# The output projection's operand turned by transposing DMAs into four tiles, in a hybrid decoder layer on eight cores

## The chip, the cores and the metric

The kernel runs on the eight cores of one Trainium2 chip. Each core computes one of the eight sequences of the batch, and no data goes from core to core. The time is the device time of the slowest core, in microseconds (us). A core has TensorE (PE, matmuls), VectorE (DVE), ScalarE (ACT), GpSimd (POOL), SyncE (SP, which here only issues DMAs) and 16 DMA engines. Matmuls write to PSUM, eight banks of 128 partitions x 2 KB.

## The reference

Each core computes, for its sequence of 4096 tokens and width 1024:

```python
h = rmsnorm(x, pre_norm_mix) * (1.0 + sc1) + sh1
z = h @ w_in                                    # (S, 2208)
cq, ckv, kpe, rq, rk, rv, rg = split(z)
y_mla = rmsnorm(mla_group(cq, ckv, kpe, positions, ...), mla_out_norm)   # 8 heads, causal softmax attention, width 512
y_ret = retention_group(rq, rk, rv, rg, positions, ret_gn_gain)          # 4 heads, width 512
mix = concatenate([y_mla, y_ret], axis=-1) @ w_out                       # (S, 1024)
x = x + g1 * rmsnorm(mix, post_norm_mix)
h = rmsnorm(x, pre_norm_ffn) * (1.0 + sc2) + sh2
f = (silu(h @ w_gate) * (h @ w_up)) @ w_down                             # d_ff 2816
x = x + g2 * rmsnorm(f, post_norm_ffn)
```

The product with `w_out` contracts over the 1024 columns of `[y_mla, y_ret]`. PE wants the contracted index on the partitions, and the rows of y have tokens there, so each block of y has to be turned first.

## The kernel before

The sequence is cut into 8 superblocks of 512 tokens and 32 blocks `tb` of 128. The program has a projection part, eight attention stages `s` (one per superblock of queries) and a feed-forward part (again by superblocks `sb`). The retention output of each block is parked in DRAM (`yg`), and the attention output of a superblock, four blocks side by side in the tile `Y0`, is parked in DRAM too (`ym`), except that of the last stage.

**Attention.** A stage consists of items. In stages 5 to 7 an item `n` is `S` (scores into a pair of banks, two Q,KT matmuls, in diagonal blocks some more), `E` (one exponential on ACT over 128x1024, into a `PT` tile) and `PV` (eight V,PT matmuls into the head's accumulator). `PV` stands two items behind `S` (LOOK = 2), and the scores have two pairs of banks in turn, so `S(n)` waits for `E(n-2)`. Stages 5, 6 and 7 have 90, 106 and 122 items.

**Output projection.** `outproj(first, last)` (L454) lists the steps of its blocks. Of block tb: `OL` loads yg (SP), `OY` scales it by the inverse norm of the attention output into the one tile `ygb` (DVE), `O1` turns the block: eight 128x128 transposes on PE into one bank, four of `Y` (superblock tile `Y1`, loaded by `YL`, or `Y0` for the last superblock) and four of `ygb`, and a DVE copy of the bank into `yT[tb % 2]`. `O2` for each half of the output columns is eight matmuls Wo,yT into a bank; it is cut into two chunks of four, `H` and `O2` in the order. DVE copies the bank to `mo` and takes its statistics, `OQ` and `OR` make the scale, `OM` applies it (DVE), `OA` adds it to x in `ox` (POOL), `OX` stores x1. `mo` is one tile: the copy of a block waits for `OA` of the block before. Blocks 0 to 7 are filled into stage 5, 8 to 15 into stage 6, 16 to 27 into stage 7, and 28 to 31 into the first superblock of the feed-forward part. In attention these steps may use banks 6 and 7 only.

**The order.** One list of steps, in plan order, serves all engines; each engine walks it and picks its own. `attend` (L469) spreads the fill of a stage over its items: after item i it adds steps until the sum of their costs (`COST`: O2 1.73 for a half, 0.865 for a chunk, O1 and P2T 0.45, queries 3.9 in all) reaches total x (i + 1) / (items - 1). Then `turns` (L334) moves every step of an engine by the offsets of the tables `MOVED`: place in the list of that engine's movable steps plus the offset, sorted. An offset of -38 is 38 places forward in time, and `S` and `PV` are a place each.

**Feed-forward.** `GU` of superblock sb and column group jj is 16 matmuls of 128x512 into two banks; ACT makes silu of one (`sgt`), DVE the product `h1T`, and then `D` multiplies by w_down. `prepare` normalises x1 again, and for superblock 0 `P2T` turns it on PE, for the others a transposing DMA does (`P2X`, L2091). Weights are loaded by POOL's queue over the spent K and V tiles (`FL`), as the heads of stage 7 end.

Of the kernel before, what the change touches and what calls it, by code (L numbers as in the profile page):

```python
# [8 lines left out]
BF16 = mybir.dt.bfloat16  # L9
# [4 lines left out]
T = 4096  # L14
D = 1024
NB = 8
# [20 lines left out]
def bcast(v, dims):  # L37
# [17 lines left out]
        "QA": (0, -6, 8, 2, -8, -12, -4, -8),  # L55
        "QB": (0, -6, 8, 0, -8, -12, -2, -4),
        "QN": (1, 1, 1, 1, -6, -6, -6, -5, 6, 4, 5, 5, 0, 0, 0, 0, -4, 0, 0, 0, -8, -8, -8, -8, 6, 6, 6, 4, 0, 0, 7, 5),
        "V": (-5, 0, 2, 3, -6, -6, -6, -6, 0, 1, 3, 4, -2, -2, 2, 4, 2, 1, 1, 1, -38, -38, -38, -36, -26, -28, -26, -24, 4, 5, 3, 3),
        "AC": (4, 0, 7, 6, 4, 0, 0, 0),
        "K": (-6, -6, -4, 0, -6, -6, -6, -6, 10, 10, 8, 8, 4, 2, 2, 0, -5, 1, 1, 1, -36, -36, -36, -34, -26, -24, -24, -22, 2, 1, 2, 3),  # L60
# [8 lines left out]
            9, 8, 8, 7, 6, 5, 4, 4, 3, 2, 1, 0, 0, 0, 0, 1, 2, -1, -2, -3, -2, -2, -2, -2, -2, -3, -2, -1, -1, -1, -2, -2, -2, -2, -2, 0, 0, 0, 0, 0, -1, 0, 0, 0, 0, 0, 0, 0, 0, -1,  # L69
            0, 0, 0, 0, 0, 0, 0, 0, -1, 0, 0, 0, 0, 0, 0, 0, 0, -1, 0, 0, 0, 0, 0, 0, 0, 0, 0, 0, 0, 0, 0, 0, 0, 0, 0, 0, 0, 0, 0, 0, 0, 0, 0, 0, 0, 0, 0, 0, 0, 0, 0, 0, 0, 1, 1, 2,  # L70
            2, 0, 0, 0, 0, -1, -1, -2, -2, -2, -2, -1, -1, 0, 0, 1, 0, 1, 0, 1, 1, 1, 0, 1, 1, 1, 1, 1, 1, 2, 1, 2, 1, 2, 1, 2, 1, 2, 2, 2, 2, 3, 2, 3, 2, 2, 2, 3, 2, 3, 3, 3, 3, 3,
            3, 4, 3, 3, 3, 4, 3, 4, 3, 4, 4, 4, 4, 4, 4, 4, 4, 4, 4, 5, 4, 5, 5, 5, 5, 5, 5, 5, 5, 5, 5, 6, 5, 6, 5, 6, 6, 6, 5, 6, 6, 6, 6, 6, 6, 7, 6, 7, 7, 8, 8, 9, 9, 7, 7, 7, 7,
            6, 6, 6, 5, 6, 5, 6, 6, 6, 6, 6, 6, 6, 5, 6, 5, 7, 6, 6, 5, 6, 6, 5, 5, 5, 5, 5, 5, 5, 6, 6, 5, 5, 5, 6, 5, 6, 5, 6, 5, 5, 5, 4, 4, 3, 4, 3, 5, 5, 5, 5, 5, 4, 4, 4, 4, 4,
            4, 5, 5, 4, 4, 3, 3, 3, 3, 3, 3, 3, 3, 3, 2, 3, 2, 2, 3, 2, 2, 2, 2, 2, 1, 2, 1, 2, 1, 2, 1, 2, 2, 2, 1, 2, 1, 2, 1, 2, 1, 2, 1, 1, 1, 2, 1, 2, 1, 2, 2, 3, 2, 1, 1, 0,
            1),
# [8 lines left out]
            6, 5, 4, 4, 3, 2, 1, 0, 0, 0, 0, 1, 2, -1, -2, -3, -2, -2, -2, -2, -2, -1, -1, 0, -1, -1, -1, -2, -1, -2, 0, 0, 0, 0, 0, 0, -1, 0, 0, 0, 0, 0, 0, 0, 0, -1, 0, 0, 0, 0, 0,  # L84
            0, 0, 0, -1, 0, 0, 0, 0, 0, 0, 0, 0, -1, 0, 0, 0, 0, 0, 0, 0, 0, 0, 0, 0, 0, 0, 0, 0, 0, 0, 0, 0, 0, 0, 0, 0, 0, 0, 0, 0, 0, 0, 0, 0, 0, 0, 0, 0, 1, 1, 2, 2, 0, 0, 0, 0,
            -1, -1, -2, -1, -1, -1, -1, -1, 0, 0, 1, 0, 1, 0, 1, 1, 1, 0, 1, 1, 1, 1, 1, 1, 2, 1, 2, 1, 2, 1, 2, 1, 2, 2, 2, 2, 3, 2, 3, 2, 2, 2, 3, 2, 3, 3, 3, 3, 3, 3, 4, 3, 3, 3,
            4, 3, 4, 3, 4, 4, 4, 4, 4, 4, 4, 4, 4, 4, 5, 4, 5, 5, 5, 5, 5, 5, 5, 5, 5, 5, 6, 5, 6, 5, 6, 6, 6, 5, 6, 6, 6, 6, 6, 6, 7, 6, 7, 7, 8, 8, 9, 9, 7, 7, 7, 7, 6, 6, 6, 5, 6,
            5, 6, 6, 6, 6, 6, 6, 6, 5, 6, 5, 7, 6, 6, 5, 6, 6, 5, 5, 5, 5, 5, 5, 5, 6, 6, 5, 5, 5, 6, 5, 6, 5, 6, 5, 5, 5, 4, 4, 3, 4, 3, 5, 5, 5, 5, 5, 4, 4, 4, 4, 4, 4, 5, 5, 4, 4,
# [101 lines left out]
    },  # L190
    "sp": {
        "CG": (1,),
        "CS": (1, 5, -5, -2, -4, 0, 0, -3),
        "X": (3, 3, 0, 0, -6, -6, -3, -1, -11, -6, 1, 1, -7, -6, 1, 1, -12, -11, 0, 1, -5, -4, 0, 0, -8, -4, -1, 0),
        "CF": (-4,),
        "CW": (-2,),
# [2062 lines left out]
```

## Time and profile before

| | |
|---|---|
| median of 3 runs | 1965.95 us (1962.86 to 1969.9) |
| the profiled execution | 1963.4 us |
| its span, slowest core (core 5) | 1961.8 us |
| spans of the eight cores | 1944.3 to 1961.8 us |
| granted TensorE clock, eight cores | 0.988 to 0.993 of full speed |
| busy on core 5 | PE 94%, PE weight loads 49%, ACT 46%, DVE 44%, POOL 27% |
| DMA | 199.01 MB, mean 101 GB/s |

The span runs from the first to the last instruction of a core. Times in the rows below are in us from its start, for core 5, the slowest; "mean ns" is of one instruction. Consecutive matmuls overlap in the pipeline, so the time that one takes from the stream is the distance of starts and not its duration. An idle time in square brackets stands ahead of its instruction and names what ended it. The output projection is in the rows from 685 to 1075 us.

### The profile page before, as it was taken

What the parts mean: (1) busy time and instruction counts of PE and PEld (TensorE: products, weight loads), DVE (VectorE), ACT (ScalarE), POOL (GpSimd) and SP (SyncE); (2) the same over time, 40 slices, a digit from 0 to 9 for tenths busy, and PEclk for the clock granted to TensorE, in tenths of its full rate; (3) what the DMA queues carried; (4) which work ended last, traced back from release to release, by engine and by line L of the source; (5) the groups of instructions that cost most, each with busy time, mean ns of one, the idle gap of its engine ahead of it and who ended that gap; (6) DMA issues with size and microseconds to landing.
All of it is one profiled execution on the core that took longest, in us unless ns stands there. A gap on an engine that the chain in (4) does not pass through costs nothing.

```text
span 1961.8 us, 40963 instructions; the slowest of 8 cores (1944.3 to 1961.8 us)
## 1 busy us (share of the span) xinstructions
PE 1837.9 (94%) x13520; PEld 968.4 (49%) x13520; DVE 869.1 (44%) x1942; ACT 906.4 (46%) x1496; POOL 539.0 (27%) x875
## 2 busy tenths in 40 slices
PE   1779889999999899999999999999999999999998
PEld 1344555556565455565554444444444444444443
DVE  4477666786655656555456232122222212122121
ACT  2536477677777688888881221121212212121111
POOL 3264443433423233334333130201102020110202
PEclk9889999999999899999999999999999999999999
DMA  9876543231111633645889650131303112130202
GB/s 213 197 161 144 132 108 91 68 80 53 51 55 50 176 114 129 172 136 159 190 184 175 126 172 0 65 86 39 112 1 123 28 70 81 44 108 1 87 1 75
DMA packets 120113, 199.01 MB, mean 101 GB/s; under 512 B 38248, under 2 KB 69608, under 8 KB 119912
## 3 DMA queue, kind: packets, MB, share of 16 engines
q1 hardware_dynamic: 89384, 163.05, 26.7%
q0 software_dynamic: 30528, 33.36, 11.7%
q8 instruction: 117, 1.92, 0.4%
q14 instruction: 84, 0.69, 0.1%
HBM read 167.67 MB, written 50.53 MB: 111 GB/s over the span
## 4 chain that ended last, share of the span: by engine, by line
PE 84%; DMA 5%; ACT 3%; issue 2%; DVE 2%; SPq 1%; POOL 1%; another core or an unknown queue 0%; POOLq 0%; ACTq 0%; DVEq 0%
PE bank L883 83%; DMA W<-w 2%; PE bank L886 2%; ACT PT L1153 2%; SPq L1890 1%; ACT PS L1153 1%; DMA wof<-wout 1%; DMA cqT<-cqT_scr 1%; DMA xt<-x 1%; DVE rs L1340 0%; DVE KT L1351 0%; POOL qp L1695 0%; DMA kpT_scr<-kpT 0%; POOL lst L1695 0%
## 5 line engine op out<-in xcount | busy, mean ns | idle before, releaser
L883 PE MATMUL bank<-Q,KT 96*128 96x512 bf16 (+3 forms) x1152 | 355.3, 362 | 23.9 <-ACT PS L1153 15.7
L1153 ACT ACTIVATE PT<-bank 128x1024 bf16<-128x1024 f32 x318 | 309.4, 1022 | 59.3 <-PE bank L883 57.8
L1153 ACT ACTIVATE sgt<-bank 128x512 bf16<-128x512 f32 x176 | 105.2, 598 | 469.7 <-PE bank L883 469.7
L883 PE MATMUL bank<-Wd,h1T 128*128 128x512 bf16 x1408 | 305.2, 379 | 0.0
L1340 DVE TENSOR_TENSOR h1T<-bank,sgt 128x512 bf16<-128x512 f32 x176 | 121.6, 691 | 398.8 <-PE bank L883 394.3
L883 PE MATMUL bank<-W,hT 128*128 128x512 bf16 (+2 forms) x1280 | 274.9, 355 | 24.3 <-DMA W<-w 8.1
L1153 ACT ACTIVATE PS<-bank 128x512 bf16<-128x512 f32 x420 | 236.0, 599 | 83.7 <-PE bank L883 81.9
L883 PE MATMUL bank<-h2Ta,KT 128*128 128x512 bf16 x1024 | 222.6, 379 | 0.0
L883 PE MATMUL bank<-h2Tb,KT 128*128 128x512 bf16 x1024 | 221.7, 379 | 0.0
L883 PEld LDWEIGHTS bank<-Wd,h1T 128*128 128x128 bf16 x1408 | 137.7, 98 | 166.2
L883 PEld LDWEIGHTS bank<-W,hT 128*128 128x128 bf16 x1280 | 114.2, 99 | 110.9 <-issue 31.0
L1348 DVE SCALAR_TENSOR_TENSOR tt<-bank,dst,G2b 128x512 f32<-128x512 f32 x64 | 45.1, 746 | 268.7 <-POOL dst L1695 268.7
L1153 ACT ACTIVATE junk<-bank 128x512 bf16<-128x512 f32 x64 | 38.2, 597 | 269.0 <-PE bank L883 269.0
L1695 POOL TENSOR_TENSOR dst<-dst 128x1 f32<-128x1 f32 x32 | 6.2, 193 | 562.8 <-ACT junk L1153 562.8
L883 PEld LDWEIGHTS bank<-h2Tb,KT 128*128 128x128 bf16 x1024 | 100.2, 98 | 120.8
L883 PEld LDWEIGHTS bank<-h2Ta,KT 128*128 128x128 bf16 x1024 | 100.0, 98 | 119.9
L883 PEld LDWEIGHTS bank<-V,PT 128*128 128x128 bf16 x2544 | 118.1, 97 | 68.5 <-issue 1.1
L883 PEld LDWEIGHTS bank<-Q,KT 96*128 96x128 bf16 x1152 | 100.8, 98 | 98.3 <-issue 43.2
L883 PE MATMUL bank<-V,PT 128*128 128x65 bf16 x2544 | 128.7, 193 | 0.0
L883 PE MATMUL bank<-Wo,yT 128*128 128x512 bf16 x512 | 128.6, 379 | 0.1
L883 PEld LDWEIGHTS bank<-V,PS 128*128 128x128 bf16 x1680 | 100.1, 97 | 52.4 <-issue 2.3
L883 PE MATMUL bank<-V,PS 128*128 128x65 bf16 x1680 | 119.2, 193 | 0.6 <-ACT PS L1153 0.5
(190 smaller groups left out, 2240.7 us busy)
## 6 DMA issues: line engine op xcount, KB each, us to landing
xr<-x_scr SPq DMA_DIRECT2D x64, 512.0 KB, 3.9
ox<-x SPq DMA_DIRECT2D x32, 512.0 KB, 4.1
x_scr<-ox SPq DMA_DIRECT2D x32, 512.0 KB, 3.9
out<-xr SPq DMA_DIRECT2D x32, 512.0 KB, 2.9
xt<-x SPq DMA_DIRECT2D x28, 512.0 KB, 4.5
yg_scr<-yn SPq DMA_DIRECT2D x32, 256.0 KB, 2.1
wadb<-w_ada POOLq DMA_DIRECT2D x8, 1024.0 KB, 11.6
yg<-yg_scr SPq DMA_DIRECT2D x32, 256.0 KB, 3.8
```

The costliest lines, as they stand in the source:

```text
L883: return pe.matmul(out, lhsT=l, rhs=r, start=first, stop=final, **kw)
L886: return pe.transpose(out=out, in_=src, identity=K.identb)
L1153: return act.activation(out=out, in_=src, func=func, **kw)
L1340: return dve.tensor_tensor(out=out, in0=p, in1=q, op=op)
L1348: return dve.scalar_tensor_tensor(out=out, in0=p, scalar=s, in1=q, op0=op0, op1=op1)
L1695: return pool.tensor_tensor(out=out, in0=p, in1=q, op=op)
L1890: return sp.dma_start(out=out, in_=src).then_inc(K.sem(sem), 16)
```

## The change

A block is no longer turned on PE. `O1` goes, with its DVE copy, and so does the superblock load `YL`. SP issues two transposing DMAs for each block, into one of four tiles `yT` (before: two): `YA` turns the attention half, straight from DRAM (`ym`) or from `Y0` for the last superblock, `YB` turns `ygb`. `O2` waits on PE for both (32 counts of the tile's semaphore). `OY` of the next block, on DVE, waits for both too, before it writes `ygb` again. `YA` is listed two blocks ahead, `YB` one block ahead of its `O2`. The tables of offsets are changed for all engines: the order of the output projection's steps, of `GU(0, 0)` and of `P2T` moves with them. The diff, with the parts of the tables that matter (each second list of a name is the new one; the first three lines are the end of the new S table, stages 6 and 7; the lines under the old GU list are the end of the new H table, whose last 56 entries are the first chunks of blocks 0 to 27, two a block):

```diff
...
+            7, 7, 6, 7, 7, 6, 7, 7, 6, 7, 7, 6, 7, 6, 6, 7, 6, 6, 6, 5, 5, 5, 5, 5, 6, 5, 6, 6, 6, 6, 7, 6, 7, 7, 7, 7, 8, 8, 9, 9, 10, 8, 7, 8, 8, 8, 8, 8, 8, 8, 8, 8, 8, 8, 7, 8,
+            8, 8, 8, 7, 8, 8, 8, 8, 8, 8, 7, 8, 8, 8, 8, 7, 8, 8, 8, 8, 8, 8, 8, 8, 8, 8, 8, 7, 8, 8, 8, 8, 7, 8, 8, 8, 8, 8, 8, 7, 7, 8, 7, 8, 7, 8, 8, 8, 8, 8, 8, 8, 8, 8, 8, 8, 7,
+            8, 8, 7, 7, 6, 6, 6, 6, 6, 6, 6, 6, 6, 7, 6, 7, 6, 7, 7, 7, 7, 7, 7, 8, 8, 8, 8, 8, 7, 8, 8, 8, 8, 7, 7, 7, 6, 6, 5, 5, 4, 4, 3, 2, 1, 1, 1, 2),
...
-        "O1": (5, 0, 0, 0, 0, 0, 0, 0, 3, -4, -6, -10, -14, -16, -20, -24, -36, -28, -28, -24, -22, -24, -20, -18, -12, -10, -8, -6, 4, 3, 2, 1),
-        "O2": (3, 0, 0, 0, 0, 0, 0, 0, 0, 0, 0, 0, 0, 0, 0, 0, 0, -2, -4, -6, -6, -10, -10, -12, -14, -16, -16, -20, -20, -22, -24, -26, -28, -28, -26, -28, -22, -22, -22, -26,
-            -20, -20, -20, -22, -14, -18, -16, -20, -10, -12, -6, -6, -6, -6, -6, -6, 4, 3, 2, 2, 2, 1, 0, 0),
-        "P2T": (-6, -6, -6, -2),
-        "GU": (-4, -2, -2, -4, -4, -5, -3, -2, -3, 0, 0, 0, 0, 0, 0, 0, 0, 0, 0, 0, 0, 0, 0, 0, 0, 0, 0, 0, 0, 0, 0, 0, 0, 0, 0, 0, 0, 0, 0, 0, 0, 0, 0, 0),
+            -10, -12, -12, -16, -21, -22, -24, -24, -28, -32, -36, -38, -38, -38, -38, -38, 2, -2, -2, -2, -4, -4, -6, -6, -6, -8, -8, -10, -10, -10, -12, -12, -4, -8, -12, -16, -18,
+            -22, -26, -30, -32, -36, -38, -38, -38, -38, -38, -38, -38, -32, -34, -36, -38, -38, -38, -38, -38, -38, -38, -38, -38, -38, -38, -38, -36, -38, -38, -38, -28, -30, -32,
+            -34),
+        "O2": (0, -2, -2, -4, -4, -4, -6, -6, -8, -8, -8, -10, -10, -12, -12, -12, -6, -10, -14, -18, -20, -24, -28, -32, -34, -38, -38, -38, -38, -38, -38, -38, -34, -34, -36,
+            -36, -38, -38, -38, -38, -38, -38, -38, -38, -38, -38, -38, -38, -36, -38, -38, -38, -30, -30, -32, -34, 3, 2, 0, 0, 0, 0, 0, 0),
+        "P2T": (-34, -36, -34, -30),
+        "GU": (-32, -1, 0, -1, -2, -2, 0, 0, 0, 0, 0, 0, 0, 0, 0, 0, 0, 0, 0, 0, 0, 0, 0, 0, 0, 0, 0, 0, 0, 0, 0, 0, 0, 0, 0, 0, 0, 0, 0, 0, 0, 0, 0, 0),
...
-        "GU": (-1, 0, 0, 0, 0, 0, 0, 0, 0, 0, 0, 0, 0, 0, 0, 0, 0, 0, 1, 1, 2, 2, 1, 1, 2, 2, 4, 3, 2, 1, 0, 0, 0, 0, 0, 0, 0, 0, 0, 0, 0, 0, 0, 0),
+        "GU": (-15, 0, 0, 0, 0, 0, 0, 0, 0, 0, 0, 0, 0, 0, 0, 0, 0, 0, 0, 1, 1, 2, 1, 1, 2, 2, 4, 3, 2, 1, 0, 0, 0, 0, 0, 0, 0, 0, 0, 0, 0, 0, 0, 0),
...
-        "OY": (-8, -1, -2, -1, -3, -2, -2, -2, -12, -2, -3, -2, -2, -3, -3, -3, -8, -5, -4, -3, -3, -1, -2, -2, -3, -2, -2, -2, 3, 2, -1, -1),
+        "OY": (-8, -1, -5, -7, -11, -14, -15, -16, -27, -25, -25, -24, -22, -16, -15, -16, -22, -19, -19, -18, -18, -18, -13, -17, -19, -18, -17, -17, 2, 1, -4, -8),
...
-        "YL": (-8, 0, -3, 0, 0, 1, 1),
+        "YA": (-39, -39, -9, -12, -2, -1, 0, 0, -8, -4, -2, -2, 1, 0, 0, 0, -7, -2, 1, 1, 1, 0, 0, 1, 2, 0, -1, -2, 2, 2, 0, -4),
+        "YB": (4, 2, -1, -3, -6, -7, -6, -4, -9, -8, -8, -8, -5, -6, -6, -4, -8, -6, -5, -5, -5, -6, -5, -6, -7, -8, -8, -5, 4, 2, -1, -3),
...
@@ -453,15 +452,12 @@
 def outproj(first, last):
-    out = ([("YL", first)] if first < NB - 1 else []) + [("OL", first * 4), ("OL", first * 4 + 1), ("OY", first * 4), ("O1", first * 4)]
+    out = [("OL", first * 4), ("OL", first * 4 + 1), ("YA", first * 4), ("YA", first * 4 + 1), ("OY", first * 4), ("YB", first * 4)]
     for tb in range(first * 4, last * 4 + 4):
         more = tb < last * 4 + 3
-        s = (tb + 1) // 4
-        turn = more and tb % 4 == 3
-        out += [("OK", tb)] + ([("YL", s)] if turn and s < NB - 1 else []) + [("O2", tb, 0)]
-        out += [("OL", tb + 2)] if tb + 2 < last * 4 + 4 else []
-        out += [("OY", tb + 1)] if more else []
-        out += [("O2", tb, 1)] + ([("O1", tb + 1)] if more else [])
+        out += [("OK", tb)] + ([("YA", tb + 2), ("OL", tb + 2)] if tb + 2 < last * 4 + 4 else []) + [("O2", tb, 0)]
+        out += [("OY", tb + 1), ("YB", tb + 1)] if more else []
+        out += [("O2", tb, 1)]
         out += [("OQ", tb), ("OR", tb), ("OM", tb), ("OA", tb), ("OX", tb)]
     return out
         self.y0 = t("Y0", 2048, BF16, 129024)
-        self.y1 = t("Y1", 2048, BF16, 133120)
-        self.yT = [t(f"yT{i}", 1024, BF16, o + 20480 + 2048 * i) for i in range(2)]
+        self.yT = [t(f"yT{i}", 1024, BF16, (o + 20480 + 2048 * i) if i < 2 else 133120 + 2048 * (i - 2)) for i in range(4)]
         self.ygb = t("ygb", 512, BF16, o + 34816)
@@ -1085,29 +1080,14 @@
                         x = mm(K.ps[K.b(*acc)][:, j * 65:(j + 1) * 65], pt[:, p0:p0 + 128], K.v[kb // 4][:, vo:vo + 65], fresh, kb == 4 * s + j, skip_group_check=True)
                         fresh = False
             x.then_inc(K.sem("pv"), 1)
-        elif kind == "O1":
-            tb = a[0]
-            s, j = tb // 4, tb % 4
-            ym = K.y0 if s == NB - 1 else K.y1
-            if j == 0:
-                if s == NB - 1:
-                    pe.wait_ge(*K.gone("A", s, 7))
-                else:
-                    pe.wait_ge(K.sem("ym_in"), 16 * (s + 1))
-            pe.wait_ge(*K.got("yb", tb))
-            for c in range(4):
-                tr(pb[:, c * 128:(c + 1) * 128], ym[:, j * 512 + c * 128:j * 512 + (c + 1) * 128])
-            for c in range(4):
-                x = tr(pb[:, (4 + c) * 128:(5 + c) * 128], K.ygb[:, c * 128:(c + 1) * 128])
-            x.then_inc(*K.tell_full(*name))
         elif kind == "O2":
             tb, hf = a
             if hf == 0 and not rest:
-                pe.wait_ge(*K.gone("O1", tb))
+                pe.wait_ge(K.sem(f"yT_in{tb % 4}"), 32 * (tb // 4 + 1))
                 if tb == 0:
                     pe.wait_ge(*K.got("wos", 15))
             for c in part:
-                x = mm(ps, K.yT[tb % 2][:, c * 128:(c + 1) * 128], K.wo[:, c * D + hf * 512:c * D + (hf + 1) * 512], c == 0, c == 7)
+                x = mm(ps, K.yT[tb % 4][:, c * 128:(c + 1) * 128], K.wo[:, c * D + hf * 512:c * D + (hf + 1) * 512], c == 0, c == 7)
             if not half:
                 x.then_inc(*K.tell_full(*name))
         elif kind == "P2T":
@@ -1606,14 +1586,8 @@
             if tb % 4 == 0:
                 dve.wait_ge(*K.got("osv", tb // 4))
             if tb:
-                dve.wait_ge(*K.full("O1", tb - 1))
+                dve.wait_ge(K.sem(f"yT_in{(tb - 1) % 4}"), 32 * ((tb - 1) // 4 + 1))
             ts(K.ygb, K.yg[tb % 2], K.sv[tb // 4][:, tb % 4:tb % 4 + 1], ALU.mult).then_inc(K.sem("yb"), 1)
-        elif kind == "O1":
-            tb = a[0]
-            dve.wait_ge(*K.full(*name))
-            if tb >= 2:
-                dve.wait_ge(*K.full("O2", tb - 2, 1))
-            cp(K.yT[tb % 2], pb).then_inc(*K.tell_gone(*name))
         elif kind == "O2":
             tb, hf = a
             dve.wait_ge(*K.full(*name))
@@ -2006,16 +1980,35 @@
             sp.wait_ge(*K.gone("A", s, 6))
             sp.wait_ge(*K.gone("A", s, 7))
             go(dr["ym"][s], K.y0, "ym_out")
-        elif kind == "YL":
-            s = a[0]
-            if s < NB - 1:
-                sp.wait_ge(K.sem("ym_out"), 16 * (s + 1))
-                if s == 0:
-                    sp.wait_ge(K.sem("yg_out0"), 256)
-                    sp.wait_ge(K.sem("yg_out1"), 256)
-                else:
-                    sp.wait_ge(*K.full("O1", s * 4 - 1))
-                go(K.y1, dr["ym"][s], "ym_in")
+        elif kind == "YA":
+            tb = a[0]
+            b, j = tb // 4, tb % 4
+            if tb < 2:
+                sp.wait_ge(*K.got("xn", 31))
+            elif tb < 4:
+                sp.wait_ge(K.sem("yg_out0"), 256)
+                sp.wait_ge(K.sem("yg_out1"), 256)
+            else:
+                sp.wait_ge(*K.full("O2", tb - 4, 1))
+            if b < NB - 1:
+                sp.wait_ge(K.sem("ym_out"), 16 * (b + 1))
+                rows = dr["ym"][b][:, j * 512:(j + 1) * 512]
+            else:
+                sp.wait_ge(*K.gone("A", b, 6))
+                sp.wait_ge(*K.gone("A", b, 7))
+                rows = K.y0[:, j * 512:(j + 1) * 512]
+            sp.dma_start_transpose(out=K.yT[tb % 4][:, 0:512].rearrange("p (c n) -> p c n", c=4), in_=rows).then_inc(K.sem(f"yT_in{tb % 4}"), 16)
+        elif kind == "YB":
+            tb = a[0]
+            sp.wait_ge(*K.got("yb", tb))
+            if tb < 2:
+                sp.wait_ge(*K.got("xn", 31))
+            elif tb < 4:
+                sp.wait_ge(K.sem("yg_out0"), 256)
+                sp.wait_ge(K.sem("yg_out1"), 256)
+            else:
+                sp.wait_ge(*K.full("O2", tb - 4, 1))
+            sp.dma_start_transpose(out=K.yT[tb % 4][:, 512:1024].rearrange("p (c n) -> p c n", c=4), in_=K.ygb).then_inc(K.sem(f"yT_in{tb % 4}"), 16)
         elif kind == "WL":
             i = a[0]
             if i < 2:
@@ -2092,7 +2085,7 @@
             sb, j = a
             sp.wait_ge(*K.got("pxn", sb, j))
             if sb == 1:
-                sp.wait_ge(*K.full("O1", 31))
+                sp.wait_ge(*K.full("O2", 31, 1))
             else:
                 sp.wait_ge(*K.full("GU", "u", sb - 2, NJ - 1))
             sp.dma_start_transpose(out=K.h2T[sb % 2].rearrange("p (c n) -> p c n", c=8)[:, :, j * 128:(j + 1) * 128],
```

## Rows read from the trace of the kernel before

**Rows 1.** The page: busy us, share of the span, instructions.
```profile
PE 1837.9 (94%) x13520; PEld 968.4 (49%) x13520; DVE 869.1 (44%) x1942; ACT 906.4 (46%) x1496; POOL 539.0 (27%) x875
```

**Rows 2.** Windows: length, busy us (instructions) of PE, PEld, DVE, ACT, POOL; clock, DMA, GB/s.
```profile
685.00:1022.00 337.00, 330.10 (x3799) 199.49 (x3798) 193.83 (x367) 290.91 (x305) 121.10 (x136) 1.00 0.57 154
...
1042.27:1075.32 33.05, 33.03 (x177) 15.79 (x176) 22.00 (x37) 2.99 (x5) 9.34 (x11) 1.00 1.02 194
```

**Rows 3.** Waits of ACT, 685 to 1022: us in total, times, longest.
```profile
ACT PT L1153 <- PE bank L883: 44.7, 109, 2.4
```

**Rows 4.** Timeline of PE, 926 to 934: start, us, line, operation, operands.
```profile
926.91 1.02 PE L883 MATMUL bank<-Wo,yT 128*128 128x512 bf16 x4
927.77 0.60 PE L883 MATMUL bank<-Q,KT 96*128 96x512 bf16 x2
...
929.12 1.02 PE L883 MATMUL bank<-Wo,yT 128*128 128x512 bf16 x4
...
930.43 0.60 PE L883 MATMUL bank<-Q,KT 96*128 96x512 bf16 x2
...
933.88 0.38 PE L883 MATMUL bank<-Q,KT 96*128 96x512 bf16 x1
```

**Rows 5.** Timeline of ACT, 745 to 750.
```profile
745.61 3.85 ACT L1153 ACTIVATE PT<-bank 128x1024 bf16<-128x1024 f32 x4 [0.40 <-PE bank L883]
```

**Rows 6.** Groups by line: operands, shapes, count; busy us, mean ns; idle before.
```profile
L1351 DVE COPY yT<-bank 128x1024 bf16<-128x1024 bf16 x32 | 22.0, 689 | 2.5 <-DVE bst L1625 1.7 <-PE bank L886 0.8
...
L886 PE MATMUL bank<-identb,ygb 128*128 128x128 bf16 x128 | 12.4, 219 | 0.0
```

**Rows 7.** Timeline of PE in the feed-forward part.
```profile
1042.27 0.39 PE L886 MATMUL bank<-identb,Y 128*128 128x128 bf16 x4
...
1042.72 3.62 PE L883 MATMUL bank<-h2Ta,KT 128*128 128x512 bf16 x16
1046.17 3.62 PE L883 MATMUL bank<-Wo,yT 128*128 128x512 bf16 x16
...
1071.87 3.62 PE L883 MATMUL bank<-Wo,yT 128*128 128x512 bf16 x16
```

**Rows 8.** Timeline of PE, 745 to 748, a slot with the transposes.
```profile
745.53 0.60 PE L883 MATMUL bank<-Q,KT 96*128 96x512 bf16 x2
...
746.21 0.39 PE L886 MATMUL bank<-identb,Y 128*128 128x128 bf16 x4
...
746.77 0.59 PE L883 MATMUL bank<-Q,KT 96*128 96x512 bf16 x2
...
747.69 0.59 PE L883 MATMUL bank<-Q,KT 96*128 96x512 bf16 x2
```

**Rows 9.** Timeline of PE, 916 to 919, the same slots empty.
```profile
916.44 0.60 PE L883 MATMUL bank<-Q,KT 96*128 96x512 bf16 x2
...
917.68 0.59 PE L883 MATMUL bank<-Q,KT 96*128 96x512 bf16 x2 [0.40 <-ACT PT L1153]
...
918.59 0.59 PE L883 MATMUL bank<-Q,KT 96*128 96x512 bf16 x2
```

**Rows 10.** Timeline of DVE in the feed-forward part.
```profile
1039.70 0.47 DVE L1344 TENSOR_SCALAR ygb<-yg,sv 128x512 bf16<-128x512 f32 x1
...
1058.26 0.69 DVE L1351 COPY mo<-bank 128x512 f32<-128x512 f32 x1 [2.45 <-POOL ox L1695]
...
1067.03 0.69 DVE L1351 COPY mo<-bank 128x512 f32<-128x512 f32 x1 [0.62 <-POOL ox L1695]
```

**Rows 11.** Instructions on tile xn2b: issue ns and landing us, min/median/max.
```profile
L2098 SPq DMA_TRANSPOSE h2Tb<-xn2b x16: 1217/1221/1700, 1108.2 to 1754.8; - x16
...
DMA to landing us min/median/max: 3.0/3.2/5.9
```

**Rows 12.** DMA issues, 1032 to 1078: count, KB each, median us to landing.
```profile
yg<-yg_scr SPq DMA_DIRECT2D x2, 256.0 KB, 8.8
```

## What the change does to the time: the prediction

> **What bounds the kernel now.** I read the page's busy times first: PE is busy 94% of the span, DVE and ACT under half [rows 1]. That says PE, but it averages over stages. The change touches the blocks of the output projection alone, from 685 us (attention stages 5 to 7) to 1075 us (first feed-forward block), so the stretches come next. In the attention part PE shows 330.1 of 337 us busy, ACT 290.9, DVE 193.8; in the feed-forward part PE is busy 33.03 of 33.05 us, and the DMA engines are full (share 1.02) [rows 2]. Third, ACT's waits in the attention part: its exponentials wait for PE 44.7 us in 109 pieces [rows 3]; 290.9 + 44.7 = 335.6 is the stretch. So attention lasts as long as ACT's work and what ACT waits for PE; a PE instruction is worth only what it adds to those waits. In the feed-forward part PE alone sets the time.
>
> The timeline shows how the two interlock. An item is a score product (Q,KT x2), eight V,PT and one exponential; between items stand chunks of four Wo,yT matmuls. From chunk to chunk with two items between is 2.21 us (926.91 to 929.12), all PE: 0.86 for the chunk (926.91 to 927.77) and 0.67 for each item [rows 4]. ACT takes 3.85 us for four exponentials, 0.96 each [rows 5]. Without a chunk PE can't go on at 0.67: the scores have two places, so a product waits for the exponential two items back, and after a slot of 0.67 come slots of 1.24 and 0.92 us.
>
> **The change part by part.**
>
> *Transposes off PE.* 32 groups of eight go, 128 transposes of ygb [rows 6] and as many of Y. A group takes 0.45 us from its start to the next instruction (1042.27 to 1042.72) [rows 7]. 32 x 0.45 = 14.4 us of PE work. What of it is on the path differs by place.
>
> Four groups (blocks 28 to 31) stand in the feed-forward part between matmuls without a gap: 4 x 0.45 = 1.8 us gained.
>
> Twenty-eight (12.6 us) stand in attention, mostly in the second slot after a chunk. That slot is 1.24 us long (745.53 to 746.77), the next 0.92 (to 747.69) [rows 8]. The same two slots also occur with nothing in them: 916.44 to 917.68 is 1.24, with PE waiting 0.40 for the exponential, and to 918.59 is 0.91 [rows 9]. So the slot is as long without the transposes, and at an unchanged order 0 of 12.6 us is gained. The cover is the exponential; without it, as where a group stands right behind a chunk (929.12 to 930.43 is 1.31, not 0.86 [rows 4]), a group costs its 0.45. Of the 28 I found one such.
>
> *The new order.* What can be gained in attention is the long interval that each group now makes. From chunk to chunk an interval of n items costs, over ACT's 0.96 an item: n = 2: 2.21 - 1.92 = 0.29; n = 3: 0.67 + 1.24 + 1.53 = 3.44 (930.43 to 933.88 [rows 4]) - 2.88 = 0.56; n = 4: 0.67 + 1.24 + 0.92 + 1.53 = 4.36 - 3.84 = 0.52. Now 28 blocks x 4 = 112 chunks make about 28 long intervals (one per block) and 84 of two: 28 x 0.52 + 84 x 0.29 = 38.9 of the 44.7 us; the rest are query projections and irregular places. With all 112 pairs it would be 32.5, a gain of 6.4. For what the new order makes of it I read the tables of the diff. They move chunks of stage 7 and late stage 6 by -38 places and scores by 6 to 8, nearly one shift for all, so the spacing stays the planner's: its fill in stage 7 costs 12 blocks x 3.46 + 4 x 0.45 = 43.3 over 121 items, and a chunk of 0.865 comes every 2.42 items; in stage 6, with 31.6 over 105, every 2.9. Only where the shift grows (stage 5, where 2.4 are pressed to 2.2, and the first 20 chunks of stage 6) do pairs arise. That is 5 long intervals in stage 5, 12 in stage 6, 20 of 48 in stage 7: 37 x 0.56 + 75 x 0.29 = 42.5, a loss of 3.6. Against it, the present order has irregular places (three times a chunk of eight, six single items) that may go, worth up to 3 by the same sums. I take 0, near the middle, with -6.4 and +4 as the ends.
>
> *Copies off DVE.* 32 x 689 ns = 22.0 us [rows 6] leave an engine busy 194 of 337 us that PE does not wait for: 0. But the chain of DVE and POOL that empties a block, from one mo copy to the next block's (1058.26 to 1067.03), lasts 8.77 us [rows 10], and four pairs take 8.84. Where pairs stand in a row it just keeps up; head evacuations in it may cost some tenths a block: 0 to +3, I take 0.
>
> *Transposing DMAs.* 64 of 128x512 come, seven loads of Y go. The trace has transposing DMAs of 128x1024 only, which landed 3.0 to 5.9 us after issue, median 3.2; their issue takes SP 1.22 us [rows 11]. A half may cost the whole 1.22 or half of it: 39 to 78 us of SP in 400 us; I take 1.22. None with its source in DRAM is shown; the nearest row is the 256 KB load of yg, median 8.8 us where the DMA engines are full [rows 12]. Behind a waiting YA or YB in SP's queue stand loads and stores of x and loads of yg. A block lasts 11 us in attention (three pairs and one four), the first half is issued two blocks ahead and the second one ahead: even 1.2 + 8.8 is hidden, so 0.
>
> A page speaks against this exchange. The Trainium skill, VectorE: DVE Perf Modes, "The three transpose paths", gives 390 ns for a 128x128 transpose on TensorE and 1309 ns through the DMA crossbar, and its rules advise TensorE when PSUM will do. The trace has neither rate: eight on PE took 0.45 us, eight in one DMA landed after 3.2. By the page's 390 ns the exchange would take 32 x 8 x 0.39 = 100 us from PE.
>
> *New waits.* DVE's scaling of block tb waits for YB(tb-1) to land, as ygb is one tile; behind it on DVE stand mo copies, head evacuations and h1T products, which PE's banks wait for. In attention a block is 11 us long: 0. P2X(1) now waits for the last O2, long before it is wanted: 0. GU(0,0) and the four P2T come 30 to 36 places earlier, into a tail of attention that ACT bounds: PE's 3.45 us (1042.72 to 1046.17 [rows 7]) make an interval of 2 x 0.67 + 3.45 = 4.79 where they and two items apart take 1.92 + 3.45 = 5.37, 0.6 gained; but ACT's first sgt, with its table switch, comes into that tail too and can cost up to the 4.79 - 1.92 = 2.9 that ACT idles there. -0.6 to +2.9; before has such a place already, so 0.
>
> Sum: -1.8 on the profiled execution's 1963.4 us (1.6 of it outside the span of 1961.8), 1961.6. The median of the runs is 1965.95, 2.5 above that execution; the same step from there gives 1964.2.
>
> **The rivals.** *Pairs everywhere*: -6.4 - 1.8 = -8.2, 1957.8. For it: the stretch has some 300 exponentials [rows 2] for 112 chunks, so pairs would leave 75 items over. Against: the one shift of stage 7. Its far end is that PE never idles more than now, -14.4, 1951.6; only chunks smaller than four would do that.
>
> *The second half lands late in the feed-forward part (the other side).* The DMA engines are full there and 256 KB took 8.8 us. The scaling of block 28 ended at 1040.2 [rows 10]. If YB lands 9 us after issue, O2 of 28 can start at about 1050, against 1045.7 (1046.17 less one group): 4.3 late. Each next block follows by 0.5 + 0.3 + 9 = 9.8, where PE came round every (1071.87 - 1046.17) / 3 = 8.6 [rows 7]: 3 x 1.2 more. PE stands 7.9 us: +6.1 net, 1972.1; h1T, held on DVE by the same wait, adds to it. It decides from a landing of some 5 us on. Against it: no transposing DMA took over 5.9, and the diff puts the scaling of blocks 30 and 31 earlier.
>
> *Nothing changes*: the 1.8 us go into stalls of the same size, 1966.
>
> **How the numbers follow.** About 0.3%, 5.9 us, is what a measurement of this kernel can tell from no change. Forecast, with the last rival that hardly differs: 0.45. Pairs everywhere or better: 0.33. Late landing, or the worse ends of order and tail together (+4 + 2.9 + 3 - 1.8): 0.22. Faster by over 0.3% is below 1960.1, which is the pairs case, 0.33; slower is above 1971.9, 0.20, as part of the last case stays under it; within, 0.47. The range 1955 to 1974 leaves out the far end of the pairs case and that of the late landing, one in ten each. The forecast's own range is 1960 to 1970.
>
> **What would show it.** Right: intervals of two items still 2.21 us and longer ones 3.44 and 4.36 with nothing in their slots; PE's busy time down by less than 14, its waits for exponentials up by nearly 12; ACT's waits in attention still about 45; no gap on PE ahead of Wo,yT after 1040. Wrong: ACT's waits near 38 (the order), or PE idle until a yT DMA, or DVE's scaling waiting for one.

## The result, and the profile after

The kernel after takes 1998.95 us (median of 6 runs, 1992.91 to 2144.38), the kernel before beside it 1969.57 (1962.86 to 1973.78): ratio 1.0149, 95% interval 1.0123 to 1.0174. The change costs 29 us where I forecast a gain of 1.8; the time lies outside the range. In some executions the cores of one die run at a lower clock; ratios leave these out, and "mean core" below is the mean span of all cores of the dies that ran undisturbed: 1987.8 us after, 1955.6 to 1957.3 before in three groups of runs. It is steadier than the slowest core (standard errors 0.3 to 1.6 us).

All rows of after are of core 3, the slowest of the profiled execution (2000.41 us, span 1998.9). Its page, the line that answers to [rows 1], and the DMA packets (before: 120113 packets, 38248 of them under 512 B):

```profile
PE 1846.2 (92%) x13264; PEld 963.0 (48%) x13264; DVE 855.1 (43%) x1910; ACT 908.6 (45%) x1496; POOL 537.8 (27%) x875
...
DMA packets 153921, 203.72 MB, mean 102 GB/s; under 512 B 72952, under 2 KB 104312, under 8 KB 153720
```

PE has 256 instructions fewer and is busy 8 us longer than on the core of [rows 1]. Most of that, 6.5 us, lies before 200 us, far ahead of the changed steps, where its granted clock is 0.76 to 0.79 from 50 us on (before: 0.86 to 1.00). The timeline of PE in the feed-forward part, for [rows 7]:

```profile
1051.96 7.07 PE L878 MATMUL bank<-h2Ta,KT 128*128 128x512 bf16 x32
1081.95 7.05 PE L878 MATMUL bank<-Wo,yT 128*128 128x512 bf16 x24 [22.92 <-DMA yT<-ygb]
1088.84 3.62 PE L878 MATMUL bank<-h2Ta,KT 128*128 128x512 bf16 x16
```

PE stands for 22.92 us in one piece, ahead of O2 of block 28, until the second half of its turned operand has landed. On the eight cores this wait is 19.4 to 23.2 us. Behind it 24 matmuls take 6.89 us to the next start, where 24 at the pace of [rows 7] take 5.17. The windows of PE's clock (columns as in [rows 2]) say why:

```profile
1022.00:1060.00 38.00, 33.53 (x265) 17.29 (x263) 8.06 (x20) 22.56 (x25) 6.02 (x8) 1.00 0.74 128
1060.00:1065.00 5.00, 0.00 (x0) 0.00 (x0) 0.00 (x0) 0.00 (x0) 0.00 (x0) 0.66 0.96 166
1065.00:1085.00 20.00, 3.05 (x8) 1.13 (x9) 1.09 (x2) 0.00 (x0) 0.00 (x0) 0.50 0.98 171
1085.00:1090.00 5.00, 5.00 (x24) 2.23 (x23) 3.49 (x7) 0.00 (x0) 0.18 (x1) 0.96 0.30 81
```

The granted clock was 1.00 while PE worked, fell while it stood and was 0.50 (the level of 1.2 GHz) when it came back: 1.7 us more. The DMA share is 0.96 to 0.98 in the stall and 0.30 when it ends. SP's timeline and the windows' DMA issues (KB each, median us to landing) show who was under way:

```profile
1045.30 0.33 SPq L1864 DMA_DIRECT2D G2b<-g_scr  x1
1046.12 16.71 SPq L2000 DMA_TRANSPOSE yT<-Y  x4
1062.97 5.36 SPq L2011 DMA_TRANSPOSE yT<-ygb  x1
1068.43 2.06 SPq L1864 DMA_DIRECT2D yg<-yg_scr  x1
1082.53 1.19 SPq L2011 DMA_TRANSPOSE yT<-ygb  x1
```

```profile
q0 software_dynamic: 3148, 5.24, 85.3%
q1 hardware_dynamic: 3008, 1.44, 22.6%
...
Wd<-wd POOLq DMA_DIRECT2D x4, 1024.0 KB, 25.6
...
yg<-yg_scr SPq DMA_DIRECT2D x1, 256.0 KB, 14.2
yT<-Y SPq DMA_TRANSPOSE x4, 21.1
```

These are of 1045 to 1083; q0 is POOL's queue and q1 is SP's. The four first halves (YA 28 to 31) hold SP for 16.71 us, where the shortest issue of such a DMA is 1.17. YB 28, whose operand was ready at 1053.3, is issued behind them at 1062.97 and lands at 1081.8, 18.8 us later. Beside them POOL's queue moves four 1 MB loads of w_down. The two queues moved nearly as many packets each (3148 and 3008), but 5.24 MB against 1.44. From 1064 to 1078, when both had work all the time, the counts are equal:

```profile
q0 software_dynamic: 1226, 2.45, 96.1%
q1 hardware_dynamic: 1226, 0.29, 16.6%
```

The Trainium skill, DMA: Bandwidth & Descriptors, "Queues, rings and completion order", says that each DMA engine takes the queues with work in turn, at packet granularity. The trace agrees: SP's queue gets one packet for each of POOL's, and as its packets are small it gets 0.29 MB where POOL's gets 2.45.

A turn of 128x512 is 544 packets of 256 bytes and less (the window 1087.7 to 1090.4, in which one YB lands alone):

```profile
DMA packets 544, 0.13 MB, mean 49 GB/s; under 512 B 544, under 2 KB 544, under 8 KB 544
```

At 1226 packets in 14 us a turn takes about 6 us of SP's queue (an estimate from these two rows), and the turns stand in one queue: the four YA land at 1059.9, 1066.7, 1073.3 and 1079.2. So YB 28 is late in three ways with one cause: it is issued 9.6 us after its operand is ready, three YA are still ahead of it in the queue then, and each turn moves slowly beside the loads. The loads are not new. The kernel before has them at the same place, with a third of the packets on SP's queue (core 5, 1032 to 1078):

```profile
q0 software_dynamic: 3152, 5.24, 75.8%
q1 hardware_dynamic: 947, 2.96, 19.1%
...
Wd<-wd POOLq DMA_DIRECT2D x4, 1024.0 KB, 28.9
```

For the rest of the time I split the eight cores' spans by events that all kernels have: the starts of the 318 exponentials of stages 5 to 7 (from the timeline of ACT; the numbers 12, 108, 120 and 317 count from 0), the last V,PT matmul and the first Wd,h1T. Means over the eight cores of the profiled execution, in us (e1 to e11 are the experiments below):

| | to exp. 12 | 12 to 108 | 108 to 120 | 120 to 317 | to last V,PT | to first D | to the end |
|---|---|---|---|---|---|---|---|
| before | 669.2 | 113.0 | 13.4 | 225.7 | 2.6 | 84.9 | 845.3 |
| after | 674.9 | 109.6 | 18.9 | 228.3 | 4.1 | 106.3 | 846.7 |
| e1 | 673.5 | 110.3 | 20.2 | 229.6 | 4.1 | 84.9 | 845.0 |
| e2 | 675.3 | 109.8 | 20.3 | 229.2 | 4.1 | 100.9 | 846.5 |
| e3 | 674.5 | 110.4 | 19.8 | 228.9 | 4.0 | 98.7 | 846.0 |
| e4 | 668.6 | 109.7 | 16.0 | 229.5 | 4.1 | 105.9 | 846.1 |
| e5 | 672.9 | 113.0 | 13.4 | 225.1 | 2.5 | 84.9 | 845.1 |
| e6 | 668.0 | 114.9 | 13.5 | 229.5 | 2.6 | 84.9 | 845.9 |
| e7 | 667.4 | 113.7 | 22.6 | 225.1 | 2.5 | 84.9 | 845.6 |
| e8 | 668.0 | 110.2 | 16.1 | 228.4 | 4.0 | 84.9 | 845.4 |
| e9 | 671.0 | 113.9 | 13.4 | 226.2 | 2.5 | 84.9 | 845.3 |
| e10 | 669.9 | 109.3 | 13.4 | 230.6 | 4.1 | 84.9 | 844.9 |
| e11 | 668.0 | 110.8 | 13.5 | 225.7 | 2.6 | 84.9 | 845.0 |

The first column varies between cores by up to 20 us and between kernels by some 5 with nothing changed there (e5 changes nothing before exponential 12), so it carries no verdict. The others are sharp: in the kernel before the column 12 to 108 is 113.0 to 113.3 on all eight cores. The kernels after, e1, e2 and e3 have one order there and show how far its columns vary from execution to execution: 109.6 to 110.4, 18.9 to 20.3 and 228.3 to 229.6. The change gains 3.4 us to exponential 108, loses 5.5 in the next twelve, 2.6 up to the last exponential, 1.5 behind it, and 21.4 in the feed-forward part. On core 3 the last term is 22.8 and comes out as 22.92 stall + 1.7 clock - 1.8 for the four groups of transposes.

### The profile page after: what moved, and what is told of

Read it like the earlier page. It is cut to its first block, busy times and chain, and to the rows that moved or that the text cites. A ratio compares the mean times of both kernels' runs of the same rounds, so it can differ in the third digit from the quotient of the medians.

```text
span 1998.9 us, 40463 instructions; the slowest of 8 cores (1977.6 to 1998.9 us)
## 1 busy us (share of the span) xinstructions
PE 1846.2 (92%) x13264; PEld 963.0 (48%) x13264; DVE 855.1 (43%) x1910; ACT 908.6 (45%) x1496; POOL 537.8 (27%) x875
## 4 chain that ended last, share of the span: by engine, by line
PE 79%; DMA 7%; ACT 4%; SPq 3%; issue 3%; DVE 2%; POOL 1%; another core or an unknown queue 0%; POOLq 0%; ACTq 0%; DVEq 0%
PE bank L878 78%; SPq L1864 3%; ACT PT L1133 2%; DMA waf<-w_ada 2%; DMA yT<-ygb 1%; PE bank L881 1%; ACT PS L1133 1%; DMA wof<-wout 1%; SPq L2000 1%; DMA cqT<-cqT_scr 1%; DMA xt<-x 1%; DMA ym_scr<-Y 1%; DVE rs L1320 0%; DMA h2Tb<-xn2b 0%; POOL qp L1669 0%
## 5 line engine op out<-in xcount | busy, mean ns | idle before, releaser
L878 PE MATMUL bank<-W,hT 128*128 128x512 bf16 (+2 forms) x1280 | 289.3, 369 | 17.0 <-ACT hT L1133 4.6
## 6 DMA issues: line engine op xcount, KB each, us to landing
wadb<-w_ada POOLq DMA_DIRECT2D x8, 1024.0 KB, 11.9
```

What stands on the lines that cost most here:

```text
L878: return pe.matmul(out, lhsT=l, rhs=r, start=first, stop=final, **kw)
```

## Experiments

**The tail and one store, four edits of the kernel after.**

e1: blocks 28 to 31 by PE again, in the order of the kernel before.

```diff
 def outproj(first, last):
+    pe = first == NB - 1
...
         elif kind == "O2":
-                pe.wait_ge(K.sem(f"yT_in{tb % 4}"), 32 * (tb // 4 + 1))
+                if tb < 28:
+                    pe.wait_ge(K.sem(f"yT_in{tb % 4}"), 32 * (tb // 4 + 1))
+                else:
+                    pe.wait_ge(*K.gone("O1", tb))
```

> The kernel after, but blocks 28 to 31 are turned by TensorE and a copy of VectorE, in the order that the kernel before has there; blocks 0 to 27 stay with the transposing DMAs, and every other offset stays. Theory A (most of the loss is the four blocks in the feed-forward part: TensorE stood 19.6 to 24.2 us on the eight cores until the turned block 28 had landed, and the half clock behind it cost about 3 us more, while four turns by TensorE cost 1.8): 24 to 29 us less than the kernel after's loss of 29.4, that is a ratio to before of 1.001 to 1.004, no wait of PE for a yT DMA behind 1040 us, and a granted clock of 1.00 in 1045 to 1110. Rival B (the loss is spread over the attention stages, where the turns by DMA load the queues): the ratio stays above 1.008.

Measured: 1976.96 and 1984.08 us (two runs, too few for an interval), beside 1963.43 to 1971.34 of before; mean core 11.9 us over before, where after is over 30. From the last V,PT to the first D 84.9 us on all cores, as before. The windows of core 5, with the DMA engines as full as in after:

```profile
1045.00:1110.00 65.00, 64.97 (x332) 30.35 (x329) 36.43 (x67) 8.58 (x15) 22.29 (x26) 1.00 0.96 185
```

PE has no gap and keeps its clock. Theory A holds for the 21.4 us, but it had the whole at 2 to 8 us over before: the attention part holds more than I had put there (12 to 317 is 8.0 us over before in this run).

e2: two steps moved on SP. `EDIT` takes a step out of an engine's order and puts it right ahead of another.

```diff
+EDIT = {
+    "sp": ((('YB', 28), ('YA', 30)), (('YB', 29), ('YA', 31)),),
+}
...
+        for name, ahead in EDIT.get(engine, ()):
+            own.remove(name)
+            own.insert(own.index(ahead), name)
```

> The kernel after with two steps moved on SyncE: the second half of block 28 (YB 28) is issued ahead of the first halves of blocks 30 and 31, YB 29 ahead of that of block 31. Theory A1 (the stall is mostly the place in SyncE's queue: the four YA took 16.7 us to issue and YB 28, whose operand was ready at 1053.3, came behind them at 1063): YB 28 is issued 7 to 9 us earlier, and the stall falls from 22.9 to about 14; the ratio falls from 1.0149 to about 1.010. Theory A2 (the stall is mostly the landing beside the loads of w_down: 18.8 us for YB 28): it lands at the end of those loads whatever its place, the stall falls by under 3 us, ratio 1.013 or more.

Ratio 1.0137 (1.0083 to 1.0191). The timelines of SP and PE on core 1:

```profile
1050.45 3.87 SPq L2007 DMA_TRANSPOSE yT<-Y  x2
1057.78 2.92 SPq L2018 DMA_TRANSPOSE yT<-ygb  x1
1060.89 5.49 SPq L2007 DMA_TRANSPOSE yT<-Y  x1
1077.94 1.17 SPq L2018 DMA_TRANSPOSE yT<-ygb  x1
```

```profile
1077.37 6.57 PE L885 MATMUL bank<-Wo,yT 128*128 128x512 bf16 x16 [14.01 <-DMA yT<-ygb]
```

YB 28 goes out as soon as its operand is ready and still takes 19.5 us to land. All of PE's waits for yT together are 15.0 to 18.4 us on the eight cores (after: 19.6 to 24.2), the part to the first D is 5.4 shorter. So going ahead of YA 30 and 31 is worth about 5 us, and the rest stays: A2 in the main, A1 for a quarter. The 19.5 us are not one turn's own time either, as YA 28 and 29 are still ahead of it in the queue.

e3: the same hook on POOL, `"pool": ((('FL', 'd', i), ('FL', 'g', 5)) for i in 0 to 3)`.

> The kernel after with one change of order on GpSimd: the four 1 MB loads of w_down (issued at 1045.8, in front of the first blocks of the feed-forward part) are issued behind the last block but one (OA 30). Theory A2 (the transposing DMAs are slow because the loads hold the DMA engines): the four YA are issued in 1.2 to 1.5 us each instead of 4.2, YB 28 lands about 3 us after its issue, the stall of PE ahead of Wo,yT falls below 4 us, the clock stays at 1.00; the ratio falls to 1.002 to 1.005 unless the late weights now hold D(0, 0), which would show as PE waiting for the Wd DMA. Theory A1 (queue place and the issue time of a transposing DMA alone): the stall stays above 12 us.

Ratio 1.0124 (1.0074 to 1.0174). On core 6, SP's timeline, the landings and PE's waits from 1040 to 1150:

```profile
1048.49 6.41 SPq L2007 DMA_TRANSPOSE yT<-Y  x4
1055.82 1.19 SPq L2018 DMA_TRANSPOSE yT<-ygb  x1
...
yT<-ygb SPq DMA_TRANSPOSE x4, 2.4
...
PE bank L885 <- DMA late<-wg: 10.0, 1, 10.0
PE bank L885 <- DMA late<-wu: 5.2, 1, 5.2
```

Without the four loads of w_down beside them four YA take 6.41 us to issue instead of 16.71, the four YB land 2.4 us after issue in the median, and PE's waits for yT in the whole kernel are 0.5 to 2.8 us on the eight cores. It is the contention with the weight loads. But the loads are due: the moved megabytes now hold `late`, the last columns of GU(0, ..), and PE waits 15.2 us for those. The part to the first D is only 7.6 shorter. The stretch needs both, and one has to wait for the other.

e4: `"sp": ((('YS', 5), ('QO', 7)),)`.

> The kernel after with one step moved on SyncE: the store of the attention output of stage 5 (YS 5) is issued ahead of the loads of the last stage's queries (QO 7, sixteen DMAs, 12.4 us), as in the kernel before; now it stands behind them, lands 10 us late, and holds VectorE ahead of the first head of stage 6 and, behind it, the copies that free the banks of the output projection. Theory: the step of 4.1 to 6.1 us between exponentials 108 and 120 (against before) goes to under 1.5; the ratio falls by 0.0015 to 0.003, to about 1.0125. Rival (the first blocks' turns, not the store, hold VectorE there): nothing changes, 1.0145 or more.

Ratio 1.0136 (1.0107 to 1.0164). The step 108 to 120 falls from 18.9 to 16.0, not to 13.4 as in before, and differs by core (14.2 to 19.3). In after DVE's timeline has, on core 3,

```profile
799.48 0.18 DVE L1547 RECIPROCAL rd<-bank 128x4 f32<-128x4 f32 x1 [10.09 <-DMA ym_scr<-Y]
```

and behind it the copies of mo for which PE waits (2.82 and 1.12 us). That wait, for the store YS 5, is one cause. A second is left; e10 finds it.

**Is the turn by PE hidden in attention?** Two edits of the kernel before.

```diff
 # e5
-                tr(pb[:, c * 128:(c + 1) * 128], ym[:, j * 512 + c * 128:j * 512 + (c + 1) * 128])
+                if tb >= 28:
+                    tr(pb[:, c * 128:(c + 1) * 128], ym[:, j * 512 + c * 128:j * 512 + (c + 1) * 128])
             for c in range(4):
-                x = tr(pb[:, (4 + c) * 128:(5 + c) * 128], K.ygb[:, c * 128:(c + 1) * 128])
+                if tb >= 28 or c == 3:
+                    x = tr(pb[:, (4 + c) * 128:(5 + c) * 128], K.ygb[:, c * 128:(c + 1) * 128])
...
 # e6
+            for again in range(2 if tb < 28 else 1):
```

> The kernel before, with TensorE's work for the turn of blocks 0 to 27 cut from eight transposes to one (the last), so that VectorE's copy reads the same 128 columns eight times; order, waits, banks and copies are as before, and part of the turned operand is left out. It takes 28 x 7/8 x 0.45 = 11 us of TensorE from the attention stages. The prediction's term (the turns lie under the exponentials): the way from exponential 12 to exponential 317 stays at 352.1 us within 1, and the time within 0.2% of before. Rival (they were on the path wherever TensorE has a queue): 5 to 11 us less, ratio 0.994 to 0.997.

> The kernel before, with the eight transposes of blocks 0 to 27 done twice into the same bank; nothing else changes. It adds 28 x 0.45 = 12.6 us of TensorE in the attention stages. If they lie under the exponentials, with 0.45 to spare: 0 to 2 us more between exponentials 12 and 317, ratio 1.000 to 1.001. If there is no slack behind them: up to 12.6 us more, ratio 1.006. Between the two the result says how much slack stands beside a turn.

e5: ratio 1.0006 (0.9995 to 1.0017); 12 to 317 takes 351.5 us against 352.1. Of 11 us taken from PE 0.6 arrive. e6: ratio 1.0033 (1.0015 to 1.0052); 358.0 us, so 5.9 of the 12.6 us added. A turn by PE lies under the exponentials almost whole, and there is room for about half of a second one.

**The mechanism without the new order.** e7 has the diff of e1 and tables of offsets recomputed so that every engine has the order of the kernel before, with YA and YB right ahead of the load that waits for the same scaling:

```diff
-    ... OX6 OK8 YS5 OX7 QO7 OK9 OL11 OL12 OX8 ...
+    ... OX6 OK8 YS5 OX7 QO7 OK9 YA9 YB9 OL11 YA10 YB10 OL12 OX8 ...
```

> The mechanism alone: blocks 0 to 27 by transposing DMAs as in the kernel after (YA and YB stand in SyncE's order right ahead of the load OL two blocks later), blocks 28 to 31 by TensorE, and every other step on every engine in exactly the order of the kernel before. Theory C (the order costs the loss in attention, and the DMAs cost nothing there): exponentials 12 to 317 take 351 to 353 us, no step between 108 and 120, span within 0.15% of before, though the new order's gain of 3.2 us by exponential 108 is gone too. Theory D (that gain comes from the transposes taken off TensorE): 3 to 4 us less at exponential 108 and at the end, ratio 0.998. Theory E (the DMAs hold VectorE's scaling or SyncE's loads also in this order): 3 us or more behind before at the end, ratio over 1.0015, with waits for a yT DMA on VectorE ahead of a copy of mo.

Ratio 1.0037 (1.0022 to 1.0053), mean core 8.3 us over before. But all of it is one step, on the eight cores 8.0 to 11.2 us between exponentials 108 and 120 (22.6 against 13.4 in the mean); the columns around it are 113.7 and 225.1, with 113.0 and 225.7 before. The timelines of PE and SP, core 0:

```profile
786.95 1.86 PE L887 MATMUL bank<-Wo,yT 128*128 128x512 bf16 x4 [6.86 <-DMA yT<-ygb]
```

```profile
761.02 10.99 SPq L1894 DMA_DIRECT2D Q<-qp  x16
...
774.47 2.25 SPq L2041 DMA_TRANSPOSE yT<-ygb  x1
```

and of POOL:

```profile
769.86 0.99 POOL L1887 DMA_DIRECT2D pre<-wg  x1 [7.11 <-DVE Q L1354]
770.86 0.89 POOL L1887 DMA_DIRECT2D pre<-wu  x1
```

YB 9 lands 12.3 us after issue, beside the first two loads of the feed-forward weights: the picture of the tail with two megabytes instead of four. Theory C holds but for this one step. The sixteen query loads in front were its rival, so e9 moves the weights alone.

**The edits together.** e8 is e1 and e4 in one.

> Two of the earlier edits together: the kernel after with blocks 28 to 31 turned by TensorE, and the store of stage 5's attention output ahead of the loads of the last stage's queries. If the two losses add (20 to 23 us behind the last PV, and 4 to 5 at exponentials 108 to 120): exponentials 12 to 317 take 353.4 to 354 us (352.1 before), from the last V,PT matmul to the first D 84.9 us (84.9 before), and the ratio to before is 1.000 to 1.003. If it stays over 1.004, there is a third loss that lies before exponential 12 or behind the first D.

Ratio 1.0044 (1.0025 to 1.0062), mean core 4.0 us over before. 12 to 317 takes 354.7 us, the tail 84.9. The ratio and 12 to 317 are a little above what I gave, while the mean core is at 1.0020. My text put a ratio over 1.004 down to a third loss before exponential 12 or behind the first D. The table has none: its columns from exponential 12 to the first D differ from before by -2.8, +2.7, +2.7, +1.4 and 0, together the 4.0 us of the mean core.

e9 is e7 with `"pool": ((('FL', 'g', 0), ('OR', 14)), (('FL', 'u', 0), ('OR', 14)))`, e10 is e8 with the same. e11 has e10's order on every engine up to block 15 and e9's from there.

> e7 (blocks 0 to 27 by transposing DMAs, every order as before, the last four blocks by TensorE) with one change on GpSimd: the first two 1 MB loads of the feed-forward weights (FL g 0 and u 0), issued at 770 us, right ahead of the turn that was late in e7, are issued behind block 13, some 60 us later. Theory F (the same cause as in the feed-forward part: a transposing DMA lands only when the weight loads issued beside it have passed; YB 9 was issued at 774.5 beside them and landed at 786.9): the step of 8.8 to 11.2 us between exponentials 112 and 116 is gone but for 1 us, exponentials 12 to 317 take 351 to 352.5 us (352.1 before), the mean core is within 1.5 us of before and the ratio within 0.15%. Rival (the sixteen query loads, QO 7, which keep SyncE busy for 11 us in front of that turn, are the cause): the step stays above 6 us.

> e8 (the new order, last four blocks by TensorE, the store of stage 5's output first) with the same move of FL g 0 and u 0 behind block 13. Theory F: the rest of the step between exponentials 116 and 120 in e8 (1.1 to 4.7 us, it differed by core) goes, exponentials 12 to 317 take 351.5 to 353 us and the mean core is 0 to 2 us over before (e8: 4.0 over). Rival (the step is the query loads): nothing changes against e8.

> The order of e10 on every engine up to block 15 (TensorE's item 600, the 181st of the 318 items of stages 5 to 7), and from there the order of e9, which is that of the kernel before; mechanism, the last four blocks, the store and the two weight loads as in e10. If the new order gains in stage 5 (3.2 us by exponential 108 in the kernel after) and loses only behind block 15 (2 to 3.5 us), this keeps the gain: exponentials 12 to 317 take 349.5 to 351 us, 1 to 2.5 us less than before, and the mean core 1 to 2.5 us less; the ratio 0.9985 to 0.9995, which the timing may not tell from 1.

e9: ratio 1.0004 (0.9977 to 1.0031), mean core 0.7 us under before. The step is gone on all cores (13.4 us, as before), with the query loads where they were: Theory F. What is left of the change, 28 blocks turned by DMA, costs 1.5 us between 12 and 317 in the mean (from -0.7 to +4.7 by core; on the core with most, 5.3 lie between exponentials 168 and 192, when the moved loads are under way and a turn issued beside them lands after 13.7), and nothing that the time shows. The 12 to 317 is 1.1 us over the end of my range.

e10: ratio 1.0038 (1.0022 to 1.0054), mean core 3.0 over before. The step 108 to 120 is 13.4 to 13.5 on all cores, so the two loads were its second cause. But 12 to 317 stays at 353.3 us, just over my range, and the mean core misses it too: on two cores one interval, behind exponential 196, is 7.5 and 7.9 us long. Core 0's timeline of DVE:

```profile
881.32 0.48 DVE L1371 TENSOR_SCALAR ygb<-yg,sv 128x512 bf16<-128x512 f32 x1 [7.70 <-DMA yT<-ygb]
881.72 1.41 DVE L1375 SCALAR_TENSOR_TENSOR mo<-mo,bag,G1b 128x512 f32<-128x512 f32 x2
```

The new order puts the scaling of ygb ahead of OM of an earlier block on DVE; when the turn in front of it is late, OM and with it PE's banks wait too. No weight load is near on this core. The turn lands 5.2 and 5.0 us after its issue on these two cores, and after 2.5 to 3.0 on the other six; why stays open. It is not of e10 alone: with this order e1 to e4 too have single intervals of 3.2 to 6.2 us on one or two cores, behind exponentials 225, 230 and 255. Between 120 and 300 the kernel before and e11, which has the old order there, have none over 3 us.

e11: ratio 0.9997 (0.9983 to 1.0011). 12 to 317 takes 350.1 us, 2.0 less than before; the mean core is 3.7 us less (1952.1 against 1955.8, standard error of the difference 0.9). The gain is seen in both, but the time of the slowest core doesn't tell it from 1. The new order with the transposes left on PE was not run, so how much of these 2 us needs the transposes gone is not shown.

## Why the prediction was wrong, by its steps

**The step that failed is the 0 for the transposing DMAs, and with it the last rival's "against".** The 0 was argued for attention alone, where a block lasts 11 us; for the feed-forward part only the rival had a price. The rival had the right place, the right wait and the right engines, and I sized it with a landing of 9 us (PE to stand 7.9 us, spread over four blocks) and gave it little, because "no transposing DMA took over 5.9". Measured: PE stands once, for 19.4 to 23.2 us, and that part of the kernel is 21.4 us longer. All 28 transposing DMAs behind that sentence ([rows 11] shows sixteen) were issued from 1108 us on, past the stretch with the DMA share of 1.02 [rows 2]. The only row of the full stretch was the 256 KB load of yg, 8.8 us [rows 12], and I took it for the transposing DMA's own time. Measured there: 18.8 us for YB 28, 16.71 for the issues of the four YA ahead of it on SP. I had counted 1.22 us an issue for SP everywhere, and the share of 1.02 as a state of the engines, without asking who filled them. e2 and e3 say what the stall is made of: about 5 us go when YB 28 passes two of the four YA, and nothing of it is left without the weight loads.

**The clock** was no term of the sum. It adds 1.7 us behind the stall.

**New order: 0, with -6.4 and +4 as ends.** The net lay inside: -3.4 to exponential 108 and +2.6 from 120 to the last. They come with the new order: neither the transposes alone make them (e5, removing the transposes: 0.6 in all) nor the mechanism in the old order (e7: +0.7 and -0.6). My sum for stage 5, five long intervals in place of one a block, was worth 0.5 us by its own prices; measured are 3.4, and of the loss behind, 3.9 lie between exponentials 120 and 300. So the 0 came out by two sizes that I had wrong and that nearly cancel, which is luck; the intervals were not counted again. What I didn't read is the order on SP and POOL: the store YS 5 went behind QO 7, and the turns issued there met FL g 0 and u 0 (issued at 784.3 and 785.3 on core 3), which e4 and e10 show one after the other. These cost 5.5 us in twelve exponentials, in a part where my text says "even 1.2 + 8.8 is hidden, so 0".

**Right:** the 28 groups in attention hidden (0.6 of 11 us); four groups worth 1.8 us (core 3's tail adds up with it); the DVE copies 0, as far as the columns of e7 show; SP's issue of a half DMA as long as that of a whole one (1.18 against 1.22). GU(0, 0) early, which was to be within -0.6 and +2.9, gains 1.3 us between exponentials 300 and 317 (21.5 against 22.8) and loses 1.5 behind them.

**The DVE and POOL chain**, taken at 0 out of 0 to +3, costs something in the new order. From exponential 120 to 300 PE waits 1.2 to 2.1 us for a copy of mo on the eight cores of after, and never in before and e9, which have the old order. Core 3, 817 to 1005 us:

```profile
PE bank L878 <- DVE mo L1331: 1.2, 2, 0.9
```

**What the profile was to show:** "PE idle until a yT DMA, or DVE's scaling waiting for one" was the sign for wrong, and both stand there (22.9 and 25.5 us at one place). PE's busy time was to fall by under 14 and rose by 8, most of it by the clock before 200 us, so this sign says little about the change.

## What to carry to other kernels

Time a transfer by a row from the same stretch, of the same kind, or else by its bytes and packets beside what else is under way: a landing measured in a quiet stretch (3.2 us) was six times longer beside 4 MB of weights. If work moves from an engine to the DMA queues, list for each place what every queue carries there, the issue time on the queue's engine too, and leave the old way where the queues are full; here one place cost 21 us, and the turns of the 28 other blocks, in the old order and once clear of such loads, next to nothing. And look at whether the work was on the path at all: eight transposes on PE under an exponential were nearly free (0.6 of 11 us), so there was little to win by moving them.

## What I had not expected of the hardware

The issue itself is held. The instructions on yT in after (ns min/median/max, first and last start):

```profile
L2011 SPq DMA_TRANSPOSE yT<-ygb x32: 1172/1183/5356, 689.0 to 1093.7; - x32
...
L2000 SPq DMA_TRANSPOSE yT<-Y x4: 1262/3954/6948, 1046.1 to 1055.9; - x4
```

A transposing DMA of 128x512 takes SP 1.18 us in the median, and 3.95 with a maximum of 6.95 beside the weight loads, so everything behind them in SP's order was late too. A queue can be full by packets while it moves few bytes: the 128 KB of one turn are 544 packets, 241 bytes each in the mean, and the page of after has 33,808 packets more than before, net of the seven loads of Y that went. And in the half-clock stretch behind the stall of 22.92 us the first eight matmuls took 631 ns in the median (window 1082.2 to 1085.2) where they take 379.
